# Routing scores read straight from PSUM, the shared expert moved to the banks of the routes, and an earlier fetch of the last norm's weights

**Trace summary.** The page is one execution under the profiler, slowest core; times in us unless marked ns, Lnnn a source line. Parts: engine busy times, 40 slices in busy tenths (PEclk is TensorE's granted clock), DMA queues, the critical chain, the costliest instruction groups (busy, mean ns, idle before and its releaser), DMA issues.

```text
span 2057.4 us, 36676 instructions
## 1 busy us (share of the span) xinstructions
PE 1861.8 (90%) x14647; PEld 1048.0 (51%) x14710; DVE 718.0 (35%) x1412; ACT 568.4 (28%) x1177; POOL 306.7 (15%) x373
## 2 busy tenths in 40 slices
PE   5998687779999999999869978798799999999995
PEld 2465587645444444444324647785444444444442
DVE  1232566543322322222222226664433222223222
ACT  1233353421222222222222325432212222222222
POOL 0010234016800000000000103150286000000000
PEclk9999887979999999999979987899899999999998
DMA  9834400145999999999567340002389999999991
GB/s 380 315 122 169 172 6 2 56 179 224 386 384 382 373 380 379 382 377 378 232 206 270 127 169 9 5 3 84 150 314 382 379 378 381 380 382 379 376 379 56
DMA packets 93036, 518.66 MB, mean 252 GB/s; under 512 B 12132, under 2 KB 17892, under 8 KB 35972
## 3 DMA queue, kind: packets, MB, share of 16 engines
q1 hardware_dynamic: 81024, 505.64, 63.3%
q10 hardware_dynamic: 11908, 11.55, 1.8%
HBM read 515.27 MB, written 1.90 MB: 251 GB/s over the span
## 4 chain that ended last, share of the span: by engine, by line
PE 82%; DVE 10%; DMA 3%; issue 2%; ACT 1%; DVEq 1%; PEldq 0%; ACTq 0%; PEld 0%; SPq 0%
PE P L1286 22%; PE P L739 21%; PE P L1322 11%; PE P L1268 9%; PE P L1334 8%; PE P L947 5%; DVE W L1851 2%; DVE PR L2386 2%; PE P L765 2%; DVE PR L1851 2%; DMA ring<-in_ada_w 2%; DVE ring L1851 1%; DMA ring<-in_w_in 1%; PE P L1251 1%; DMA W<-in_norm 0%
## 5 line engine op out<-in xcount | busy, mean ns | idle before, releaser
L1286 PE MATMUL P<-ring,PR 128*64 128x512 f32 x2080 | 457.6, 592 | 2.1 <-DVE PR L2386 1.4
L1286 PEld LDWEIGHTS P<-ring,PR 128*64 128x64 f32 x2080 | 151.4, 137 | 295.3 <-issue 295.3
L739 PE MATMUL P<-ring,hT 128*128 128x512 f32 (+2 forms) x640 | 266.8, 582 | 20.6 <-ACT PR L1740 9.1
L1322 PE MATMUL P<-W,z 128*64 128x512 f32 x1040 | 237.5, 598 | 2.3 <-ACT z L1766 2.3
L1851 DVE TENSOR_TENSOR PR<-P,PR 128x512 f32<-128x512 f32 (+1 forms) x136 | 87.0, 680 | 398.2 <-ACT PR L1775 378.0
L739 PEld LDWEIGHTS P<-ring,hT 128*128 128x128 f32 x640 | 126.7, 211 | 156.4 <-issue 138.7
L1268 PE MATMUL P<-z,PR 128*128 128x128 bf16 x2080 | 178.2, 219 | 0.1
L1775 ACT ACTIVATE PR<-P 128x512 bf16<-128x512 f32 x130 | 70.5, 594 | 366.2 <-PE P L1322 366.2
L1268 PEld LDWEIGHTS P<-z,PR 128*128 128x128 bf16 x2080 | 135.7, 98 | 52.1 <-issue 52.1
L1334 PE MATMUL P<-PR,z 128*128 128x512 bf16 x457 | 145.2, 389 | 15.6 <-DVE z L1851 7.0
L1268 PE MATMUL P<-z 128*128 128x128 bf16 x1040 | 142.9, 219 | 0.0
(11 more groups left out here) (376 smaller groups left out, 2338.2 us busy)
## 6 DMA issues: line engine op xcount, KB each, us to landing
ring<-in_moe_w_gu SPq DMA_DIRECT2D x130, 2048.0 KB, 10.3
W<-in_moe_w_down SPq DMA_DIRECT2D x130, 1024.0 KB, 8.6
ring<-in_ada_w SPq DMA_DIRECT2D x24, 2048.0 KB, 10.4
ring<-in_w_in SPq DMA_DIRECT2D x20, 1024.0 KB, 11.6
ring<-in_w_out SPq DMA_DIRECT2D x4, 2048.0 KB, 8.1
ring<-in_shared_w_gu SPq DMA_DIRECT2D x2, 2048.0 KB, 7.7
ring<-in_w_in SPq DMA_DIRECT2D x4, 672.0 KB, 5.1
PR<-in_gdn_conv ACTq DMA_DIRECT2D x6, 384.0 KB, 17.9
```

Of the source, the lines that this page charges most:

```text
L739: return pe.matmul(out, lhsT, rhs, start=start, stop=stop)
L1286: last = pe.matmul(P[64 * s:64 * s + 64, gb, :], xe[i][:, k, 64 * s:64 * s + 64], v3(ring[s0 + s][:, :], KD)[:, k, :], start=k == 0, stop= ...
L1322: last = pe.matmul(P[64 * s:64 * s + 64, xy[h], :], aeT[i][:, f, 64 * s:64 * s + 64], down[s0 + s][:, f, 512 * h:512 * h + 512], start=f = ...
```

**Starting point.**

| what | value |
|---|---|
| median of three runs | 2054.69 us |
| the profiled execution's own time | 2059.22 us |
| its span in the trace | 2057.4 us |
| TensorE busy | 1861.8 us, 90% of the span |
| VectorE, ScalarE, GpSimd busy | 718.0, 568.4, 306.7 us |
| share of TensorE in the chain that ended last | 82% |
| share of all DMA in that chain | 3% |
| one square of the norm on ScalarE (one group, layer 0) | 1.06 us |
| DMA busy share in the pairs of layer 0 (484 to 1000 us) | 0.96 |

**Reference program.**

```python
def moe_ffn(h, lp):
    ...
    scores = jax.nn.sigmoid(jnp.einsum('nd,de->ne', x, lp['moe_router']).astype(jnp.float32))
    sel = scores + lp['moe_bias'].astype(jnp.float32)
    ...
    _, eidx = lax.top_k(jnp.where(emask, sel, -jnp.inf), TOP_K)
    ew = jnp.take_along_axis(scores, eidx, axis=1)
    ew = ew / jnp.sum(ew, axis=-1, keepdims=True) * ROUTE_SCALE
    routed = routed_experts(x, eidx, ew, lp['moe_w_gu'], lp['moe_w_down'])
    shared = swiglu(x, lp['shared_w_gu'], lp['shared_w_down'])
    return (routed + shared).reshape(B, T, D)
...
y_prompt = rmsnorm(xp, norm_f)
```

**Modification.** Route tiles are now emptied by ScalarE, which takes both sigmoids straight out of PSUM into two halves of a wider `scores` buffer; VectorE no longer copies logits and waits for ScalarE's count instead. The shared expert's gate and up product goes to the two banks of the route tiles, and TensorE's wait for the last rows tile stands behind that product. The last norm's weights go to the buffer of `hT`, behind the loads of the second pair in the last layer.

```diff
-    t += [(("route", g), "V") for g in range(2)]
+    t += [(("route", g), "A") for g in range(2)]
...
+    def shared_banks(l):
+        early = [tiles.bank(l, ("route", g)) for g in range(2)]
+        rest = [n for n in range(8) if n not in early + [tiles.bank(l, ("pos",))]]
+        return rest[0:4] + early + rest[4:5]
...
-        normf = W1[:, 0:D]
+        normf = HT[:, 0:D]
...
                 for u in range(2):
                     main_pair(u, u, True)
+                if l == LAYERS - 1:
+                    sp.dma_start(normf, a["norm_f"].rearrange("(a n) -> a n", a=1).partition_broadcast(128)
+                                 ).then_inc(normf_in, 16)
...
             sp.wait_ge(x_done, LAYERS + 1)
-            sp.dma_start(normf, a["norm_f"].rearrange("(a n) -> a n", a=1).partition_broadcast(128)
-                         ).then_inc(normf_in, 16)
...
                 need(l, ("route", 1))
-                need(l, ("rows", 1, 1))
                 w = v3(piece("shared")[:, :], KD)
-                sh_banks = [n for n in range(8) if n != tiles.bank(l, ("pos",))]
+                sh_banks = shared_banks(l)
...
                     last.then_inc(sh_full, 1)
+                need(l, ("rows", 1, 1))
...
                 for g in range(2):
-                    act.wait_ge(logit_v, l * 4 + (2 * g + 1))
-                    act.activation(sm["scores"], sm["scores"], ACT.Sigmoid).then_inc(logit_a, 1)
+                    name = ("route", g)
+                    done(act.activation(sm["scores"][:, 64 * g:64 * g + 64], f(l, name)[:, 0:EXPERTS], ACT.Sigmoid), name)
...
                 for g in range(2):
-                    name = ("route", g)
-                    done(dve.tensor_copy(sm["scores"], f(l, name)[:, 0:EXPERTS]), name)
-                    dve.drain()
-                    dve.nop().then_inc(logit_v, 1)
-                    dve.wait_ge(logit_a, l * 2 + (g + 1))
+                    scores = sm["scores"][:, 64 * g:64 * g + 64]
+                    dve.wait_ge(empty["A"], tiles.emptied(l, ("route", g)))
                     sel, w64, st = sm["sel"], sm["w64"], sm["st8"]
-                    tt(sel, sm["scores"], small["bias"], ALU.add)
+                    tt(sel, scores, small["bias"], ALU.add)
```

More of the change, by code:

```diff
@@ L299, in build @@
         SP = sb("small_params", 3088)
-        SM = sb("small", 1732)
+        SM = sb("small", 1796)
         most = ctx.enter_context(nc.sbuf_tensor("more_blocks", [128, 1 + 2 * MORE], I32))
@@ L347, in build @@
                         ("beta", 16), ("t16", 16), ("gcs", 32), ("ngc", 16), ("egs", 32), ("nqk", 16), ("mx", 4), ("sum", 4),
-                        ("comb", 128), ("scores", 64), ("sel", 64), ("w64", 64), ("st8", 48), ("identb", 64), ("slot_w", 2), ("ecc", 8)]:
+                        ("comb", 128), ("scores", 128), ("sel", 64), ("w64", 64), ("st8", 48), ("identb", 64), ("slot_w", 2), ("ecc", 8)]:
             sm[name] = SM[:, o:o + w]
             o += w
-        assert o <= 1732
+        assert o <= 1796
         modT = sm["modT"].rearrange("p (l m k g) -> p l m k g", l=LAYERS, m=6, k=KD)
@@ L527, in build @@
         state_out = sem("state_stored")
-        logit_v = sem("logits_copied")
-        logit_a = sem("scores_ready")
         chosen_ready = sem("chosen_ready")
@@ L2337, in _ @@
                     dve.drain()
-                    tt(w64, chosen[:, g, :], sm["scores"], ALU.mult)
+                    tt(w64, chosen[:, g, :], scores, ALU.mult)
                     dve.drain()
@@ L2343, in _ @@
                     dve.drain()
-                    dve.tensor_scalar(comb[:, g, :], w64, st[:, 1:2], ROUTE_SCALE, ALU.mult, ALU.mult
-                                      ).then_inc(logit_v, 1)
+                    dve.tensor_scalar(comb[:, g, :], w64, st[:, 1:2], ROUTE_SCALE, ALU.mult, ALU.mult)
                     dve.drain()
                 dve.nop().then_inc(chosen_ready, 1)
-                sh_banks = [n for n in range(8) if n != tiles.bank(l, ("pos",))]
+                sh_banks = shared_banks(l)
                 for g in range(2):
```

**Effect.** New time over old: 0.9947, so faster.

The changed kernel took 2045.28 us (median of 6 runs, 2040.26 to 2048.06) against 2054.88 us for the kernel before (median of 6 runs, 2051.91 to 2060.66). The ratio is 0.9947 with a 95% interval of 0.9931 to 0.9962. In time that is 10.9 us less (2054.88 x 0.0053), between 7.8 and 14.2; the two medians lie 9.6 us apart. The profiled executions differ by 14.6 us (spans 2042.8 and 2057.4), but that pair alone overstates the gain: the profiled execution of before, 2059.22 us, lay above the median of its kernel.

What follows compares the result with a forecast made beforehand. The prediction took TensorE to set the pace between the norm and the pairs, with one hole in it: 2 x (4.4 hole + 2.4 clock) + 0.5 at the end = 14.1 us, so 2040.6 us, range 2037.5 to 2046.5.

Steps and rivals of the forecast that it cites:

- the time that the forecast gave without any gain in clock: Whole kernel: the forecast time if TensorE's clock did not stay higher across the seam, 2045.4 us.
- The hole, 4.4 us per layer: Between rows transposes and shared expert's first product: TensorE's idling of 4.47 us closes, about 4.4 us in each layer.
- The clock, 2.4 us per layer: Start of the shared expert's product: without the idling, six matmuls run at the higher clock, about 2.4 us more per layer.
- six slow matmuls: Behind TensorE's idling: six matmuls of the shared product took 4.79 us at granted clock 0.50; predicted in half the time.
- What closes the hole: Before the shared product: with routes emptied by ScalarE at once and the product in their banks, only TensorE's transposes precede it.
- VectorE's selection, no new wait with little margin: Before the counts: GpSimd's splits start some 2.5 us earlier and slow the second selection; product ends near 466.5, no new wait.
- The end, 0.5 us: Last norm: the 3.32 us weights fetch leaves the chain, but two squares and the root ran beside it; 0.5 us gained.
- The forecast's slower outcome: In the pairs: norm weights' fetch and shifted loads collide with a nearly full DMA stream; about 2060 us; slower: chance 0.03.
- The sum, 14.1 us: Whole kernel: 2 x (4.4 + 2.4) + 0.5 = 14.1 us faster, so 2040.6 us.

**Why the prediction was right, and where it missed.**

The forecast was 2040.6 us, 14.1 us faster, with 2037.5 to 2046.5 us as the range. The kernel took 2045.28, inside the range but near its upper end; the timed gain was 10.9 us (7.8 to 14.2). To 0.1 us that is also the time that the forecast gave without any gain in clock (2045.4). This is chance: the traces show the gain in clock in both layers, and what the timed gain lacks of the sum is another matter, told below.

**The main cause.** The shared expert's product no longer waits for ScalarE's last copy of the rows. TensorE stood still for 4.47 us of layer 0 (4.66 in layer 1) behind its transposes until that copy; now the product follows the transposes at once. With the product in the banks of the route tiles, its wait for the rows behind it and nothing else changed, the stretch from the transposes to the first gather fell from 30.75 to 23.91 us in layer 0 and from 30.92 to 24.34 in layer 1. The kernel then took 0.9939 of the time before (0.9915 to 0.9963), as the whole change did (0.9947).

The kernel before was described as writing this product to banks of rows tiles. That holds for layer 0 alone. In layer 1 the kernel's list of tiles puts the routes into the very banks that the product had before, so there only the wait moved, and it had been for tiles that the product did not touch.

**The hole, 4.4 us per layer.** Right: TensorE's idling between the transposes and the product is gone in both layers.

**The clock, 2.4 us per layer.** Right in size: the product took 13.90 us instead of 16.43. What the forecast counted as six slow matmuls are six records, of which one f32 matmul leaves two; their time was read rightly. The clock's part was tested by itself: with the hole left in its place and filled by five unused matmuls, the granted clock stayed at 1.00, and the stretch was 2.6 us shorter in layer 0 and 2.8 in layer 1. A hole of 2.34 us, left when only the sigmoids were moved, was long enough for the clock to fall too (0.60 over the next 4.3 us).

**What closes the hole.** This step missed in part. The forecast put the late rows copies down to the second sigmoid, and took the early sigmoids and the new place of the product as one cause. They are not one: the sigmoids alone won 6.3 us of 14.5 in the two stretches, the moved product alone 13.4. Once the product does not wait for the rows, it no longer matters to it when ScalarE empties them, and VectorE's old copy freed the second route within 0.5 us of the end of the transposes.

**VectorE's selection, no new wait with little margin.** Right, and the margin is thin: the second selection ended 0.9 us before the counts in layer 0. The early sigmoids made that margin smaller. GpSimd splits the rows as soon as ScalarE has copied them, and these copies now come earlier, so more of the selection runs beside GpSimd: it took 13.3 us (455.26 to 468.57) against 10.9 (452.97 to 463.88) with the product moved and the sigmoids left late, which left 2.6 us of margin (463.88 to 466.51).

**The end, 0.5 us.** The last norm's weights no longer arrive behind the last layer. Right within 0.2 us: that won 0.3 us against the trace before, 0.5 against the changed kernel with the fetch put back to the end. The forecast's slower outcome, a fuller DMA stream that holds up the pairs, did not come: the pairs of layer 1 up to the last addition took 548.19 us, and 547.67 before.

**The sum, 14.1 us.** The stretches and the end give 14.8 us, and the two traces bear this out: their spans differ by 14.6. What differs elsewhere in them nearly cancels. The changed kernel's profiled execution reached the router of layer 0 at 446.05 us, 3.1 us later than the one before, mainly since the output projection ahead of it took 30.30 us instead of 27.75; it began at a lower granted clock (0.50 against 0.79 from 400 to 410 us). It won back 2.5 us from the first gather of layer 0 to the router of layer 1 (973.87 us against 976.33) and 1.2 in the router and transposes of layer 1 (8.75 against 9.95), and lost 0.5 in the last pairs. The timed gain of 10.9 us falls short of the traces, and the profiled execution of before lay 4.3 us above its kernel's median. The interval (7.8 to 14.2) includes 14.1 only at its edge. With the product moved alone the gain was 12.5 us by the ratio (7.6 to 17.5) and 15.1 between the medians; with the whole change but the fetch at the end it was 11.9 (7.4 to 16.5) and 15.6. So whether a typical execution loses a few microseconds of the 14.8, and where, stays open: there is one trace of each kernel.

**What to carry to other kernels.**

When an engine waits for a bank, ask first which tile lies in it and whether the work could go to a bank that is free already, and then put the wait no earlier than the work that needs it. Here that won 13.4 us in the two stretches, of which 6.6 in layer 1 came from the place of the wait alone; hurrying the slow chain of selection, sigmoid and copies won 6.3. Price a hole in TensorE by its own length and by the slow matmuls behind it: here 4.5 and 2.6 us. Read such a change in the stretch that it touches, as the whole time moves by several microseconds through clock changes elsewhere.

**What the runs showed of the hardware that was not expected.**

**The same instructions meet different clocks from run to run.** Windows over the same 60 matmul records of layer 0's mixers, in which no instruction differs, first of the kernel before and then of the changed kernel with the fetch put back to the end (start and end in us, length, then busy PE, PEld, DVE, ACT, POOL; granted clock; DMA share; GB/s):

```profile
297.30:309.80 12.50, 12.43 (x60) 11.11 (x60) 5.77 (x15) 6.24 (x11) 0.00 (x0) 0.59 0.06 12
```

```profile
295.90:303.70 7.80, 7.62 (x60) 6.85 (x60) 5.78 (x15) 3.85 (x6) 0.00 (x0) 1.00 0.01 3
```

They took 12.43 us at 0.59 and 7.62 at 1.00. Over seven traces the end of layer 0's rows transposes lay between 446.7 and 455.9 us. The Trainium skill, "TensorE: Matmul & The Clock Gate", Part 1, calls the number of matmuls at the lower level at a kernel's start run-variable. These two windows show such a difference some 300 us into the program.

**The clock can fall while TensorE is shown as busy.** Windows of the changed kernel in layer 1, over the router's product (the same columns):

```profile
1453.00:1455.00 2.00, 1.62 (x15) 1.65 (x15) 0.00 (x0) 1.56 (x2) 0.00 (x0) 1.00 1.05 442
1455.00:1458.70 3.70, 3.70 (x21) 3.70 (x20) 2.19 (x16) 0.23 (x1) 0.00 (x0) 0.54 0.13 51
1458.70:1462.00 3.30, 3.30 (x18) 3.30 (x17) 2.55 (x18) 2.62 (x6) 0.25 (x1) 0.50 0.53 166
```

The product started at 1.00 and fell to half in its midst, with TensorE busy throughout; before it, TensorE had waited about 2.1 us. In layer 0 the same product ran at 0.50 from its start, for 7.06 us. So a product that is busy by the profile does not by that hold or raise the clock. Whether the wait ahead of it is what made the clock fall, as it fell behind the 2.34 us hole that was left when only the sigmoids were moved, no run here tells.

**Small VectorE operations become several times longer beside GpSimd.** Rows of VectorE and GpSimd in layer 0 of the changed kernel, first from the first selection and then from the second (start us, us, engine, line, operation, out<-in, count):

```profile
451.01 0.47 DVE L1856 TENSOR_TENSOR small<-small 128x8 f32<-128x8 f32 x2
...
452.58 0.17 DVE L2330 TENSOR_SCALAR small<-small 128x8 f32<-128x8 f32 x1
...
463.98 1.04 POOL L2520 CAST PR<-PR 128x1024 bf16<-128x1024 f32 x1
464.00 0.22 DVE L2327 TENSOR_REDUCE small<-small 128x8 f32<-128x64 f32 x1
464.30 0.74 DVE L2330 TENSOR_SCALAR small<-small 128x8 f32<-128x8 f32 x1
```

The pair of operations on 128x8 took 0.47 us in the first selection, when GpSimd was idle, and 2.28 us in the second, where GpSimd's subtraction of 128x1024 began at 456.14 and took 2.13 us. Beside GpSimd's cast a reduce with one input kept its 0.22 us, but a TENSOR_SCALAR, which also has one tensor input, took 0.74 us instead of 0.17. The Trainium skill, "GPSIMD Engine Reference", section "1. Specifications", has GpSimd share its SBUF interfaces with VectorE, with contention for VectorE instructions of two SBUF inputs or in a 2-port perf mode. The rows of two inputs agree; in which mode the TENSOR_SCALAR ran, no row here shows.
